# Attention of a hybrid decoder step on eight cores: prompt softmax steps placed by half page, mixing in four pieces, value weights as the stationary operand, nine raw buffers early

## The chip, the cores and the metric

One Trainium2 chip; the program runs on its 8 cores at once. Each core takes its own part of the rows and computes the whole trunk for them. The metric is the device time of the slowest core, in microseconds. Five engines are spoken of: TensorE (PE, with its weight loads as PEld), VectorE (DVE), ScalarE (ACT), GpSimd (POOL) and SyncE (SP), the last of which here only issues transfers.

## The reference, cut to what matters

Two layers: layer 0 mixes tokens by differential attention, layer 1 by trailing means; each is followed by a gated feed-forward layer. The change touches layer 0 alone, and there only the attention:

```python
up, us = rmsnorm(hp, mix_norm[i]), rmsnorm(hs, mix_norm[i])   # prompt 272 rows, samples 8 x 8 rows
q, k, v = diff_qkv(up, w_qkv[a])                              # 8 heads, two sub-heads of 128 for q and k, 256 wide v
...
s = jnp.einsum('bthjd,bshjd->bhjts', qf, k)
s = jnp.where(dist >= 0, s - slopes * dist, NEG_INF)
p = softmax(concat(scores)); a = p[:, :, 0] - lam * p[:, :, 1]
out = out + jnp.einsum('bhts,bshe->bthe', a, v)               # prompt: its own keys; samples: 2048 cached + 8 new
...
o = rmsnorm(o, subln_g) * (1.0 - lam_init)                    # per head
return o.reshape(b, t, D_MODEL) @ w_o
```

New keys and values are outputs too. D_MODEL is 2048, the cache has 16 pages of 128 positions a sample.

## The kernel before, in words

**Rows.** Each core holds R0 = 56 rows: the 8 rows of one sample and 48 prompt rows (its own 32, 15 that it looks back on and one more). Keys are computed for all KEYS = 280 tokens on each core. The prompt's values are not: the attention weights of a head are first multiplied with the normalised token rows x (the *mixing*, `x_half`), and the result, `mixed`, 8 heads by 56 rows for each of the 16 chunks of 128 features, is multiplied with the value weights (`v_half`). The same weights are multiplied with `xq`, the core's own tokens, for the new values.

**Precision.** Tensors are float32. The large products run as float32r: ScalarE writes a rounded copy of a weight half, `highs` (`split_hi`, L810), VectorE the remainder, `low` (`split_lo`, L1000), and TensorE multiplies with both. Tokens are stored so too, so that 112 columns are 56 rows rounded and 56 remainders. Smaller products are plain float32; each such matmul is two passes on TensorE, and the trace records each of the two.

**Stream and order.** All that is streamed is cut in units of 128 x 2048 numbers (1 MB), in two halves of 1024. `STREAM` lists weights ("w", u), cache pages ("p", n; 16 key pages, then 16 value pages) and tokens ("x", n). SyncE issues weights and tokens, POOL the pages, by an indirect transfer that looks up the page's rows. `_plan_slots` gives each item one of RAW = 7 raw buffers in turn, later more (`MORE_FROM`), whose memory other tensors hold until then; an issue waits until what the buffer held is used. Four `highs` buffers go around (SPLIT = 4), so the split of half n+4 stands right behind the work on half n. The order on ScalarE, VectorE and TensorE is one written list, walked by all three engines: `walk_queries`, `walk_keys`, `walk_values`. Each engine carries out its part of every entry, in order, with semaphores between them.

**Stages on the slowest core,** in us of the profiled span: query weights to 107, keys and key pages to 245, scores and softmax of the samples to 261.4, value pages to 388.7, value weights to 482.2, output weights to 540, then the feed-forward layers and the pooling mixer, which stream weights to the end.

**Value pages.** A page half is `page_half`: the two splits, then 4 matmuls (L1514) of a page's values with the sample's weights `probsT`. Beside the first eight pages stands the softmax of one prompt head each, in entries that several engines share: `prompt_score` (TensorE L1550 scores into bank 0 or 1; VectorE L1166 adds the distance bias, L1169 takes the maximum; ScalarE L915 exp), `prompt_weights` (VectorE L1174 reciprocal, L1178 `pick_w`), `prompt_turn` (TensorE L1557, L1560 multiply with `pick_w`, which subtracts the second sub-head and turns the result, all heads in bank 7; ScalarE L921 scales the rounded part; VectorE L1186 the remainder). After pages 9 and 13 follow two `x_half` each: per feature chunk a product (TensorE L1581, L1585 on banks 0 and 1 in turn), ScalarE L927 and VectorE L1194 into `mixed`.

**Value weights.** 16 units, two halves each, two units to a head. Tokens are stationary (112 columns), weights move (256 columns), in two banks: own tokens, and mixed ones. At a head's end two copies (`v_out`) and a fold (`v_fold`, L1614, plain float32 with a constant matrix) turn rows into columns and add the parts. `past_out` (L1523) turns the samples' result; `head_square`, `head_norm` and `head_split` normalise per head.

## Time and profile before

| | |
|---|---|
| Median of 3 runs | 1372.76 us (1372.18 to 1374.09) |
| The profiled execution's own time | 1363.19 us |
| Its span, slowest core (core 1) | 1361.3 us (8 cores: 1349.5 to 1361.3) |
| Mean granted TensorE clock of the cores | 0.923 to 0.930 |
| PE, DVE, ACT busy | 1093.7 us (80%), 972.9 us (71%), 824.5 us (61%) |
| Chain that ended last, by engine | PE 34%, DMA 31%, DVE 12%, issue 8%, ACT 8%, SP's queue 6% |
| HBM read | 387.47 MB, 286 GB/s with what is written |

Busy shares are means over stages that differ: the stages up to 540 us and those behind it have to be read apart. The chain is followed back from the last instruction; a share of it is time that the end depended on in this execution, not time that a change there would give back.

### The profile page before, as it was taken

To read this page: it belongs to the slowest core of one execution; us is meant where nothing else is said; L and a number is where in the kernel's file an instruction comes from. 1 tells how busy PE (TensorE), PEld (TensorE's weight loads), DVE (VectorE), ACT (ScalarE), POOL (GpSimd) and SP (SyncE) were. 2 spreads that over 40 slices of the span, in tenths; PEclk is the share of its full clock that TensorE was granted. 3 is DMA by queue.
4 is the path that set the end of the run, shared out by engine and by line. 5 is a ranking of instruction groups with operands and counts; after the bars stand their busy time and mean duration, and the time that the engine had idled before them with its cause. 6 is when DMAs were issued, how large, how long until landed. Compare 5 with 4: busy or idle time off the path is not lost.

```text
span 1361.3 us, 18476 instructions; the slowest of 8 cores (1349.5 to 1361.3 us)
## 1 busy us (share of the span) xinstructions
PE 1093.7 (80%) x5686; PEld 750.1 (55%) x5686; DVE 972.9 (71%) x1049; ACT 824.5 (61%) x991; POOL 129.6 (10%) x110
## 2 busy tenths in 40 slices
PE   5699998654999778999878787775899987778776
PEld 5399997433788656565545454443554544344333
DVE  6955553445755668899777777777699887768776
ACT  4545332322644456887777776664488877677664
POOL 0601111102100012000000000001200000000000
PEclk9699998765989998999999989997699999999999
DMA  9766685532585479999999999999899999999995
GB/s 283 245 233 237 228 259 162 161 121 89 192 287 210 167 241 346 348 333 344 340 341 346 332 346 346 335 347 331 306 333 348 332 347 344 334 347 337 346 346 192
DMA packets 54253, 390.16 MB, mean 287 GB/s; under 512 B 6208, under 2 KB 6224, under 8 KB 7216
## 3 DMA queue, kind: packets, MB, share of 16 engines
q1 hardware_dynamic: 49072, 354.09, 76.1%
q0 software_dynamic: 4944, 34.85, 7.8%
q8 instruction: 50, 0.82, 0.2%
q14 instruction: 43, 0.35, 0.1%
q10 hardware_dynamic: 144, 0.05, 0.0%
HBM read 387.47 MB, written 1.49 MB: 286 GB/s over the span
## 4 chain that ended last, share of the span: by engine, by line
PE 34%; DMA 31%; DVE 12%; issue 8%; ACT 8%; SPq 6%; POOL 0%; DVEq 0%; ACTq 0%; another core or an unknown queue 0%; POOLq 0%
DMA raw<-wdn 14%; DMA raw<-wgu 12%; PE ps L1374 12%; DVE low L1000 7%; PE ps L1437 7%; ACT highs L810 7%; SPq L703 5%; PE ps L1606 4%; PE ps L1514 2%; DMA raw<-wpool 2%; PE ps L1472 2%; DMA raw<-cache_v,rows_of_page 1%; PE ps L1581 1%; PE ps L1385 1%; PE ps L1351 1%
## 5 line engine op out<-in xcount | busy, mean ns | idle before, releaser
L1000 DVE TENSOR_TENSOR low<-raw,highs 128x1024 fp32r<-128x1024 f32 x700 | 852.4, 1264 | 278.7 <-ACT highs L810 277.0
L810 ACT ACTIVATE highs<-raw 128x1024 fp32r<-128x1024 f32 x700 | 704.6, 1051 | 298.1 <-DMA raw<-wdn 74.7
L1374 PE MATMUL ps<-highs,xs 128*112 128x512 f32 (+1 forms) x784 | 331.0, 422 | 98.9 <-DVE low L1000 74.0
L1374 PE MATMUL ps<-low,xs 128*112 128x512 f32 (+1 forms) x784 | 313.7, 400 | 0.0
L1374 PEld LDWEIGHTS ps<-highs,xs 128*112 128x112 f32 (+1 forms) x784 | 129.2, 165 | 260.9 <-issue 230.0
L1374 PE MATMUL ps<-highs,hid 128*112 128x512 f32 (+1 forms) x352 | 148.9, 423 | 57.7 <-DVE low L1000 57.2
L1374 PEld LDWEIGHTS ps<-low,xs 128*112 128x112 f32 (+1 forms) x784 | 130.2, 166 | 32.5 <-issue 1.9
L1374 PE MATMUL ps<-low,hid 128*112 128x512 f32 (+1 forms) x352 | 140.9, 400 | 0.0
L1374 PEld LDWEIGHTS ps<-highs,hid 128*112 128x112 f32 (+1 forms) x352 | 57.7, 164 | 136.8 <-issue 123.1
L1437 PE MATMUL ps<-xhi,highs 128*128 128x280 f32 x256 | 78.5, 307 | 0.1
L1437 PE MATMUL ps<-xhi,low 128*128 128x280 f32 x256 | 75.7, 296 | 0.0
L1437 PE MATMUL ps<-xlo,highs 128*128 128x280 f32 x256 | 75.6, 295 | 0.0
L775 POOL TENSOR_TENSOR hid<-hid,hid 128x224 fp32r<-128x224 f32 (+1 forms) x22 | 27.6, 1256 | 489.0 <-ACT hid L972 489.0
L1385 PEld LDWEIGHTS ps<-cst,rows 112*128 112x128 f32 (+1 forms) x512 | 65.2, 196 | 8.6 <-issue 4.7
L1385 PE MATMUL ps<-cst,rows 112*128 112x56 f32 (+1 forms) x512 | 63.8, 278 | 3.1 <-ACT rows L844 3.0
L1374 PEld LDWEIGHTS ps<-low,hid 128*112 128x112 f32 (+1 forms) x352 | 58.2, 165 | 14.2 <-issue 0.5
L844 ACT ACTIVATE rows<-ps 112x512 f32<-112x512 f32 (+1 forms) x60 | 35.4, 590 | 48.4 <-PE ps L1374 48.3
L1437 PEld LDWEIGHTS ps<-xhi,highs 128*128 128x128 f32 x256 | 49.5, 193 | 0.9 <-issue 0.5
L1437 PEld LDWEIGHTS ps<-xlo,highs 128*128 128x128 f32 x256 | 49.5, 194 | 0.3
L1437 PEld LDWEIGHTS ps<-xhi,low 128*128 128x128 f32 x256 | 49.4, 193 | 0.0
L764 POOL TENSOR_TENSOR sq<-h 128x224 f32<-128x224 f32 (+1 forms) x16 | 15.1, 946 | 310.8 <-DVE h L1056 291.7
L1374 PE MATMUL ps<-highs,xq 128*112 128x512 f32 x64 | 29.8, 465 | 17.3 <-DVE low L1000 17.3
(175 smaller groups left out, 1026.8 us busy)
## 6 DMA issues: line engine op xcount, KB each, us to landing
raw<-wgu SPq DMA_DIRECT2D x176, 1024.0 KB, 30.6
raw<-wdn SPq DMA_DIRECT2D x88, 1024.0 KB, 33.5
raw<-wkv SPq DMA_DIRECT2D x32, 1024.0 KB, 7.1
raw<-wq SPq DMA_DIRECT2D x16, 1024.0 KB, 13.2
raw<-wo SPq DMA_DIRECT2D x16, 1024.0 KB, 6.8
raw<-wpool SPq DMA_DIRECT2D x4, 1024.0 KB, 32.9
x_rows<-x SPq DMA_DIRECT2D x4, 560.0 KB, 9.2
raw<-x_units SPq DMA_DIRECT2D x2, 1024.0 KB, 7.4
```

The source lines that it names most:

```text
L703: sp.dma_start(raw[slot][:, :], weight(u) if kind == "w" else x_units[u]).then_inc(raw_full[slot], 16)
L764: pool.tensor_tensor(to, h, h, ALU.mult).then_inc(squared, 1)
L775: pool.tensor_tensor(hids[layer][:, at, r:2 * r], hid[:, 0:KG * r].rearrange("p (c t) -> p c t", c=KG), hids[layer][:, at, 0:r].bitcast(F3 ...
L810: act.activation(highs[(n - 1) % SPLIT][:, :], raw[slot][:, HALF * k:HALF * k + HALF], ACT.Copy)\
L844: act.activation(rows[n % 4][0:r, :], ps[block_bank(n)[0]][0:r, :], ACT.Copy).then_inc(y_out, 1)
L1000: dve.tensor_tensor(lo, raw[slot][:, HALF * k:HALF * k + HALF], hi.bitcast(F32), ALU.subtract)\
L1374: mm = pe.matmul(ps[bank][0:2 * r, :], stationary[:, c0 + c, :], w, start=(k == 0 and c == 0 and part == 0), stop=(k == last and c == KG - ...
L1385: mm = pe.matmul(out[:, at:at + r], rows[y % 4][0:2 * r, P * c:P * c + P], folds[l][0:2 * r, :], start=True, stop=True)
L1437: mm = pe.matmul(ps[b][:, 0:KEYS], w, rhs[:, c, :], start=(c == 0 and n == 0), stop=(c == DC - 1 and n == 2))
L1472: mm = pe.transpose(out[:, P * e:P * e + P], src[:, at:at + P], ident)
L1514: mm = pe.matmul(ps[2 + 2 * k + c][:, :], probsT[:, page, :], w, start=(page == 0 and part == 0), stop=(page == NPAGE - 1 and part == 1))
L1606: mm = pe.matmul(ps[bank][0:2 * R0, 0:VD], tokens, w, start=(c == 0 and part == 0), stop=(c == DC - 1 and part == 1))
```

## The change

- `prompt_score`, `prompt_weights` and `prompt_turn` become seven entries, `p_score`, `p_bias`, `p_exp`, `p_weights`, `p_turn`, `p_high` and `p_low`, each at a half page of its own (j counts 32 halves).
- The mixing stands in four pieces, after halves 20, 24, 28 and 31, on four banks. ScalarE also copies the own tokens `xq` into `mixed`, as its group 0.
- In `v_half` the weights are the stationary operand (128 columns). The moving operand is own and mixed tokens side by side: 224 columns against the rounded weights, 112 (the rounded tokens alone) against the remainders. `v_copy` and `v_add` add up the parts; the fold and the row copies are gone. The head norm is spread over units 12 to 14.
- Nine raw buffers are used from the first units to the first value page (`probs_at`, `turned_at`), by `MORE_FROM` and `LESS_FROM`; later the counts are 7, 9, 12 and 13 as others come free. The x tail comes through a raw buffer in the key stage and is split by ScalarE and VectorE, no longer by POOL.

```diff
-RAW, MORE = 7, 6
+RAW, MORE = 7, 7
...
-X_BEHIND = {9: 0, 13: 1}
+X_BEHIND = {10: 0, 13: 1}
+X_AFTER = {20: (0, 0), 24: (0, 1), 28: (1, 0), 31: (1, 1)}
+TAIL_KEY = 10
...
-MORE_FROM = {("w", U_V + 6): [PROB_SLOT, TURN_SLOT], ("w", U_WO + 8): FOLDED_SLOTS, ("w", U_WO + 10): [VALUE_SLOT],
-             ("w", U_WO + 12): [OWN_SLOT]}
+MORE_FROM = {("w", U_Q): [PROB_SLOT, TURN_SLOT], ("w", U_V + 8): [TURN_SLOT, QUERY_SLOT],
+             ("w", U_WO + 9): MIXED_SLOTS, ("w", U_WO + 12): [VALUE_SLOT]}
+LESS_FROM = {("p", NPAGE): [PROB_SLOT, TURN_SLOT]}
...
-    for page in range(NPAGE):
-        for k in range(2):
-            yield "page_half", (page, k)
-            yield from ahead(("p", NPAGE + page), k)
-            if k == 0 and page < H:
-                yield "prompt_weights", page
-                yield "prompt_turn", page
-            if k == 1 and page + 4 < H:
-                yield "prompt_score", page + 4
-        if page in X_BEHIND:
-            for k in range(2):
-                yield "x_half", (X_BEHIND[page], k)
-                yield from ahead(("x", X_BEHIND[page]), k)
-    yield "past_rows", 0
+    for j in range(2 * NPAGE):
+        yield "page_half", (j // 2, j % 2)
+        for h in range(H):
+            early = [("p_weights", 2 * h), ("p_turn", 2 * h + 2), ("p_high", 2 * h + 3), ("p_low", 2 * h + 4)]
+            late = [("p_score", 2 * h - 5), ("p_bias", 2 * h - 4), ("p_exp", 2 * h - 3)] if h >= 4 else []
+            for what, at in early + late:
+                if at == j:
+                    yield what, h
+        yield "ahead", 0
+        if j == 2 * NPAGE - 1:
+            yield "past_rows", 0
+        if j in X_AFTER:
+            yield "x_half", X_AFTER[j]
+            yield "ahead", 0
+    heads = {DC - 4: "head_square", DC - 3: "head_rate", DC - 2: "head_split"}
     for v in range(DC):
         yield "v_half", (v, 0)
-        yield from ahead(("w", U_V + v), 0)
+        yield "ahead", 0
...
         yield "v_half", (v, 1)
-        yield from ahead(("w", U_V + v), 1)
         if v % 2:
-            yield "v_out", h
+            yield "v_copy", v // 2
+        yield "ahead", 0
+        if v % 2:
+            yield "v_add", v // 2
...
+PX_BANKS = (0, 1, 6, 7)
+V_BANKS = ((0, 1), (6, 7))
...
+                    act.activation(mixed[:, first:first + KG, 0, :], xq[:, first:first + KG, :].bitcast(F32), ACT.Copy)\
+                        .then_inc(own_set, 1)
...
                     for c in range(first, first + KG):
-                        at = VD * (c - first)
-                        parts = highs[(half - 1) % SPLIT][:, at:at + VD], lows(slot, HALF * k + at, HALF * k + at + VD)
-                        for bank, tokens in ((own, xq[:, c, :]), (both, mixed[:, c, h, :])):
-                            for part, w in enumerate(parts):
-                                mm = pe.matmul(ps[bank][0:2 * R0, 0:VD], tokens, w, start=(c == 0 and part == 0),
-                                               stop=(c == DC - 1 and part == 1))
+                        tokens = mixed[:, c, 0:h + 2:h + 1, :]
+                        for j in range(2):
+                            out = ps[TURN["v", h, j][0]][:, 0:4 * R0].rearrange("p (g t) -> p g t", g=2)
+                            at = VD * (c - first) + P * j
+                            pe.matmul(out, highs[(half - 1) % SPLIT][:, at:at + P], tokens, start=(c == 0), stop=False)
+                            mm = pe.matmul(out[:, :, 0:R0], lows(slot, HALF * k + at, HALF * k + at + P),
+                                           tokens[:, :, 0:R0], start=False, stop=(c == DC - 1))
                     mm.then_inc(half_used, 1)
-                elif what == "v_fold":
-                    out, done = take((what, n))
-                    wait_free(pe, ("own", n))
-                    wait_free(pe, ("mixed", n))
-                    for f in range(4):
-                        mm = pe.matmul(out[:, R0 * f:R0 * f + R0], rows[n % 4][0:2 * R0, P * f:P * f + P],
-                                       folds[0][0:2 * R0, :], start=True, stop=True)
-                    mm.then_inc(done, 1)
```

Three places in the engines' programs. On VectorE, one page in the value-page stage, before (L1000 is the split of a half, L1186 the remainder of a turned head, L1174 and L1178 the next head's weights, L1166 and L1169 bias and maximum of a later head):

```order
L1000 TENSOR_TENSOR low2_121<-raw2_108,highs2_45 128x1024
L1174 RECIPROCAL small_135<-small_135 128x1
L1178 TENSOR_SCALAR pick_w1_103<-cst_133,small_135 128x48
L1186 SCALAR_TENSOR_TENSOR prompt_pT0_95<-ps7,small_135,prompt_pT0_95 128x48
L1186 SCALAR_TENSOR_TENSOR prompt_pT1_96<-ps7,small_135,prompt_pT1_96 128x48
L1186 SCALAR_TENSOR_TENSOR prompt_pT2_97<-ps7,small_135,prompt_pT2_97 32x48
L1000 TENSOR_TENSOR low2_121<-raw2_108,highs3_46 128x1024
L1166 SCALAR_TENSOR_TENSOR prompt_sc1_99<-cst_133,ps1 128x280
L1169 TENSOR_REDUCE small_135<-prompt_sc1_99 128x1
```

The same engine and stage after the change (L1035 splits, L1236 remainder, L1224 and L1228 weights, L1216 and L1219 bias and maximum):

```order
L1035 TENSOR_TENSOR low0_120<-raw0_106,highs3_46 128x1024
L1236 SCALAR_TENSOR_TENSOR prompt_pT0_92<-ps7,small_137,prompt_pT0_92 128x48
L1236 SCALAR_TENSOR_TENSOR prompt_pT1_93<-ps7,small_137,prompt_pT1_93 128x48
L1236 SCALAR_TENSOR_TENSOR prompt_pT2_94<-ps7,small_137,prompt_pT2_94 32x48
L1224 RECIPROCAL small_137<-small_137 128x1
L1228 TENSOR_SCALAR pick_w0_103<-cst_135,small_137 128x48
L1216 SCALAR_TENSOR_TENSOR prompt_sc2_101<-cst_135,ps0 128x280
L1219 TENSOR_REDUCE small_137<-prompt_sc2_101 128x1
L1035 TENSOR_TENSOR low1_121<-raw1_107,highs0_43 128x1024
```

The remainder of one head now stands ahead of the weights of a later head in the same half step, where before weights and remainder of one head followed each other; the bias of a later head stands in the same half step too.

On ScalarE, the same page before (L810 splits, L921 scales the rounded part of a turned head, L915 is exp):

```order
L915 ACTIVATE prompt_sc0_98,small_135<-prompt_sc0_98,small_135 128x280
L810 ACTIVATE highs2_45<-raw2_108 128x1024
L921 ACTIVATE prompt_pT0_95<-ps7,small_135 128x48
L921 ACTIVATE prompt_pT1_96<-ps7,small_135 128x48
L921 ACTIVATE prompt_pT2_97<-ps7,small_135 96x48
L810 ACTIVATE highs3_46<-raw2_108 128x1024
L915 ACTIVATE prompt_sc1_99,small_135<-prompt_sc1_99,small_135 128x280
```

And after (L842 splits, L957 scales, L951 is exp):

```order
L842 ACTIVATE highs0_43<-raw6_112 128x1024
L957 ACTIVATE prompt_pT0_92<-ps7,small_137 128x48
L957 ACTIVATE prompt_pT1_93<-ps7,small_137 128x48
L957 ACTIVATE prompt_pT2_94<-ps7,small_137 96x48
L951 ACTIVATE prompt_sc0_99,small_137<-prompt_sc0_99,small_137 128x280
L842 ACTIVATE highs1_44<-raw6_112 128x1024
L842 ACTIVATE highs2_45<-raw0_106 128x1024
```

Scaling and exp now stand together between two splits, and the next two splits follow each other, where before each split had one of them ahead.

On TensorE, the first chunk of a value-weight half before, one instruction each, output, stationary and moving operands named together, the size that of the output (`ps0` own, `ps6` mixed):

```order
L1606 MATMUL ps0<-highs0_43,xq_91 112x256
L1606 MATMUL ps0<-low3_122,xq_91 112x256
L1606 MATMUL ps6<-highs0_43,mixed_57 112x256
L1606 MATMUL ps6<-low3_122,mixed_57 112x256
L1606 MATMUL ps0<-highs0_43,xq_91 112x256
```

And after:

```order
L1659 MATMUL ps0<-mixed_58,highs0_43 128x224
L1660 MATMUL ps0<-mixed_58,low6_126 128x2x56
L1659 MATMUL ps1<-mixed_58,highs0_43 128x224
L1660 MATMUL ps1<-mixed_58,low6_126 128x2x56
L1659 MATMUL ps0<-mixed_58,highs0_43 128x224
```

The count of matmuls is the same; their outputs have 128 partitions for 112, and 224 or 2 x 56 columns for 256.

## Rows read from the trace of the kernel before

**Rows 1.** Windows of core 1: stretch, length, busy time (instructions), clock, DMA, GB/s.

```profile
core 1: us, PE busy (x) PEld busy (x) DVE busy (x) ACT busy (x) POOL busy (x), PEclk, DMA share, GB/s
261.40:345.50 84.10, 45.98 (x166) 29.93 (x166) 40.06 (x68) 25.16 (x51) 15.26 (x11) 0.62 0.31 102
345.50:388.70 43.20, 38.38 (x173) 30.19 (x171) 31.60 (x35) 28.71 (x36) 3.04 (x3) 1.00 0.65 215
388.70:482.20 93.50, 79.45 (x605) 77.53 (x606) 51.11 (x54) 41.95 (x59) 0.00 (x0) 0.93 0.62 212
540.00:900.00 360.00, 298.61 (x1193) 182.14 (x1194) 294.58 (x265) 266.86 (x299) 20.00 (x16) 0.98 1.00 341
```

**Rows 2.** Timeline at the end of the keys: start, us, instruction, idle time before.

```profile
208.43 0.94 POOL L744 DMA_INDIRECT raw<-cache_k,rows_of_page  x1 [9.47 <-PE ps L1437]
223.74 1.08 PE L1472 MATMUL ps<-cst,raw 128*128 128x128 f32 x4 [6.08 <-ACT keyT L896]
```

**Rows 3.** Chain of waits, 200 to 300 us: start, us, what.

```profile
211.21 10.70 DMA raw<-cache_v,rows_of_page
...
229.84 7.90 DMA raw<-cache_v,rows_of_page
...
288.60 1.06 PE ps L1557 x4
...
289.97 2.02 PE ps L1514 x4
```

**Rows 4.** Timeline of one value page, VectorE and ScalarE.

```profile
283.85 0.51 DVE L1166 SCALAR_TENSOR_TENSOR prompt_sc<-cst,ps 128x280 f32<-128x280 f32 x1
284.46 0.45 DVE L1169 TENSOR_REDUCE small<-prompt_sc 128x1 f32<-128x280 f32 x1
285.00 0.53 ACT L915 ACTIVATE prompt_sc<-prompt_sc,small 128x280 f32<-128x280 f32 x1 [2.51 <-DVE small L1169]
...
286.67 1.23 DVE L1000 TENSOR_TENSOR low<-raw,highs 128x1024 fp32r<-128x1024 f32 x1 [1.76 <-ACT highs L810]
...
287.81 0.16 DVE L1174 RECIPROCAL small<-small 128x1 f32<-128x1 f32 x1
288.14 0.31 DVE L1178 TENSOR_SCALAR pick_w<-cst,small 128x48 f32<-128x48 f32 x1 [0.18 <-DVE small L1174]
...
290.09 0.67 ACT L921 ACTIVATE prompt_pT<-ps,small 128x48 fp32r<-128x48 f32 x3 [3.52 <-PE ps L1560]
290.87 0.71 DVE L1186 SCALAR_TENSOR_TENSOR prompt_pT<-ps,small,prompt_pT 128x48 fp32r<-128x48 f32 x3 [2.42 <-ACT prompt_pT L921]
...
292.07 1.06 ACT L810 ACTIVATE highs<-raw 128x1024 fp32r<-128x1024 f32 x1 [1.31 <-PE ps L1514]
```

**Rows 5.** Timeline of the mixing, TensorE and ScalarE.

```profile
352.37 0.65 PE L1581 MATMUL ps<-prompt_pT,highs 128*128 128x448 f32 x2 [0.85 <-DVE mixed L1194]
...
353.75 0.57 PE L1581 MATMUL ps<-prompt_pT,highs 128*128 128x448 f32 x2
...
354.01 0.64 ACT L927 ACTIVATE mixed<-ps,gains 128x448 fp32r<-128x448 f32 x1 [1.76 <-PE ps L1585]
```

**Rows 6.** Chain of waits, a key unit and the value-weight stage.

```profile
200.11 1.55 PE ps L1437 x12
...
390.84 1.68 PE ps L1523 x16
...
406.29 1.07 PE ps L1614 x8
407.36 5.73 PE ps L1606 x48
...
416.04 1.07 PE ps L1614 x8
...
474.60 7.60 PE ps L1606 x48
```

**Rows 7.** Timeline of the first sums of squares (two recorded passes to a matmul).

```profile
20.99 4.66 PE L1414 MATMUL ps<-xsq,ones 128*128 128x224 f32 x23
```

More of the change, by code:

```diff
@@ L208, in walk_queries @@
                 yield "half", (key, k)
-                yield from ahead(("w", U_KV + key), k)
+                yield "ahead", 0
             yield "kv_out", key
@@ L233, in walk_keys @@
             if k % 2:
-                yield from ahead(("w", U_KV + i), k // 2)
+                yield "ahead", 0
         yield "kv_out", i
+        if i == TAIL_KEY:
+            yield "tail", 0
 def walk_values():
@@ L289, in walk_out, with halves_of @@
             yield from rest.get(n[2] - U_WO, [])
+def halves_of(what, n):
+    if what == "unit":
+        return [(("w", n[2]), 0), (("w", n[2]), 1)]
+    if what == "half":
+        return [(("w", U_KV + n[0]), n[1])]
+    if what == "quarter" and n[1] % 2:
+        return [(("w", U_KV + n[0]), n[1] // 2)]
+    if what == "page_half":
+        return [(("p", NPAGE + n[0]), n[1])]
+    if what == "x_half":
+        return [(("x", n[0]), n[1])]
+    if what == "v_half":
+        return [(("w", U_V + n[0]), n[1])]
+    return []
+ATTENTION = list(walk_queries()) + list(walk_keys()) + list(walk_values())
+HALVES = [half for what, n in ATTENTION for half in halves_of(what, n)]
+HALVES += [(("w", u), k) for u in range(U_WO, U_END) for k in range(2)]
+HALF_AT = {half: n for n, half in enumerate(HALVES)}
+AHEAD = itertools.count(2)
+ATTENTION = [("split", HALVES[next(AHEAD)]) if what == "ahead" else (what, n) for what, n in ATTENTION]
+assert next(AHEAD) == HALF_AT[("w", U_WO + 2), 0]
+PX_BANKS = (0, 1, 6, 7)
+V_BANKS = ((0, 1), (6, 7))
 TURN, SIGNAL = {}, {}
@@ L302, in turn @@
         count[bank] += 1
-        signals[bank] += use[0] not in ("own", "mixed")
+        signals[bank] += use[0] != "v"
         SIGNAL[use] = signals[bank]
@@ L1026, in rates @@
                 wait_free(dve, use)
+            def rates(key, use, width, count, eps, tiles=(ms, rate, newton)):
+                rate_start(key, use, width, count, eps, tiles)
+                rate_end(key, use, width, tiles)
             def norm(phase, layer, done):
```

306 lines of the change are left out of this document (159 added, 147 removed).

## The prediction, made before the changed kernel had run

> **What bounds the kernel now.** I read the stages first, from the windows view of the slowest core. From 540 us on the DMA share is 1.00 at 341 GB/s, with TensorE idle for 61 us and VectorE for 65 us of the 360: the feed-forward half waits for weights, and only an earlier start of it can move the end. The change touches what lies before. There the DMA share is 0.31, 0.65 and 0.62, no engine is busy all the time but each waits for the others in turn, and in the first 84.10 us of the value pages TensorE works 45.98 us at a granted clock of 0.62, so at the 1.2 GHz level for most of its work [rows 1]. Some forty 1 MB units (16 value pages, 2 of tokens, 16 of value weights, the first of the output weights) would need 40 x 3.07 = 123 us at 341 GB/s, of the 154 us that the terms below leave between 255 and 409, so the transfers need not hold the engines up, if slots come free.
>
> Then the chain of waits and the timelines of the places that the diff touches. At the end of the keys TensorE stands 6.08 us before its last transposes, and the chain passes through two value-page transfers: page 0 leaves at 211.21 and needs 10.70 us, the next leaves at 229.84 and needs 7.90 [rows 2, 3]. In the value pages each page of the first eight runs one head's softmax as one ring through four engines: bias and maximum on VectorE, exp on ScalarE 2.51 us after its last work, reciprocal and weights, a turn on TensorE, ScalarE's scaling, VectorE's remainder, and only then the next page half's split. ScalarE idles 3.52 and VectorE 2.42 us before their part of the turn, and VectorE 1.76 before a split [rows 4]. In the value-weight stage the chain is TensorE's own: 48 matmuls in 5.73 us, a fold of 8 passes in 1.07, and so on [rows 6].
>
> **The terms.** All are differences on the profiled execution, whose own time is 1363.19 at a span of 1361.3; the median of the runs is 1372.76, so I take the sum off the median.
>
> *A, key end.* With nine raw buffers value page 0 takes the buffer of key unit 13 instead of the one key page 11 held, so it can be issued where key page 14 now is, at 208.43, not at 211.21, and without a neighbour it should take the 7.90 that the lone one took: landing at 216.3 for 221.9 [rows 2, 3]. The second value page no longer waits for a key unit. The wait of 6.08 bounds this: 0 to -9 (the wait, and 3 us of the following transfer's). I take **-6**. The scores of the samples that follow keep their work: 0. The pool's two x-tail operations go to ScalarE and VectorE, one instruction each in a stage where both idle: 0.
>
> *C, value pages, 127.3 us now (84.10 + 43.20).* The softmax steps are spread, so that a head's exp, weights, turn and the two halves of the turned result stand in different half steps, one to three apart. Order of instructions fixes the ring that remains: VectorE's remainder of head h frees the bank in which head h+1 is turned, ScalarE's scaling of h+1 follows, behind it exp and the next split, behind that VectorE's split, and behind that its remainder of h+1. Prices: remainder .71; turn 1.37 (288.60 to 289.97 in the chain, at the lower clock level); scaling .67; exp .53; split 1.06; VectorE's split 1.23; six handoffs of .1 (284.46 + .45 to 285.00 is .09) [rows 3, 4]. Sum 6.2 us a page, 5.5 for the four pages that carry no exp; at the full clock level the turn is about .6 shorter, so 5.6 and 4.9. Four and four, and three halves before the first turn at VectorE's 1.23: 45.7 to 50.5; I take 49, since the rows there show the lower level [rows 1].
>
> The remaining 13 halves carry the mixing, 16 steps of 1.38 us (352.37 to 353.75) in four pieces of 5.5 [rows 5]. After a piece ScalarE has a last reduction (.64), a copy of own tokens of the same width (an estimate: .64), a split (1.06) and VectorE's split (1.23) before new work exists, with handoffs 3.9 us; three halves split ahead, at some 1.0 each (half of 2.02 [rows 3], taken at full level), cover 3.0 of that. Four halves then cost 5.05, a period 10.55, twice; the next has three halves, 5.5 + 3.9; then the last piece 5.5; before the first two halves 2.4. That is 38.4. The four banks keep TensorE from waiting for the reduction inside a piece (.85 before a step now [rows 5]); they are in the 1.38.
>
> Together 87.4 for 127.3: **-40**. Bounds: no idle on the busiest engine would give VectorE 36.6 us for the first part (19 splits of 1.23 and the heads' .16, .31, .71, .51, .45 [rows 4]) and TensorE 35 for the second: -56. With handoffs as dear as now, 8 us a page and 45 behind: -15.
>
> *D, value weights, 93.50 us now.* Removed: per head a fold (four plain float32 matmuls, recorded as 8 passes, 1.07 us [rows 6]) with its two row copies. A half still has 16 matmuls, with 128 stationary columns of weights and 224 or 112 moving ones, where it was 112 stationary and 256 moving. Nothing of float32r in the trace moves fewer than 256 columns, so the price is bounded. From below, by columns: 48 matmuls of 256 took 5.73, .119 each [rows 6], so .104 and .052, .156 for a pair. From above in the regular case, the spacing that 128 stationary columns show: 12 with 280 moving ones in 1.55, .129 each; but 16 plain float32 passes with only 8 moving columns still took 1.68, .105 each, and the folds' passes with 56 took .134 [rows 6]. The spacing hardly falls with the moving columns there, so I read it as a floor that loading the stationary side sets, and take .112 for either kind, .224 a pair. 32 halves x 16 x .112 = 57.3. From one fold to the next are 9.75 us now (406.29 to 416.04 [rows 6]), one head's four halves with its fold; eight of those leave 15.5 of the 93.50 for the rows of the past, the head norm and gaps. The norm is spread over three units in the change, so I keep 10 (bounds 6 and 15.5). 67.3 for 93.50: **-26** (bounds -18 and -40). ScalarE and VectorE need 1.06 and 1.23 a half, under TensorE's 1.79, so they hide; the new copies (v_copy, v_add) stand once per head behind the last half, on two pairs of banks in turn, and hide beside the next half's matmuls. Without that cover two copies a head at some .22 (ScalarE's three narrow ones took .67 [rows 4]) and as much on VectorE would cost 8 x .9 = 7 us.
>
> On the floor the Trainium skill has two sentences that pull apart. "TensorE: Matmul & The Clock Gate", section "LDWEIGHTS (loading the stationary operand)", gives a load time that goes by columns, P / 1.2 ns, thus an estimate of 107 ns for 128; the .105 above agrees. Its section "Back-to-back issue gap" gives an isolated gap that goes by moving columns, N / 2.4 + 2.5 ns at the full clock level, and by that a pair would cost an estimated 145 ns; it is the first rival's rule.
>
> *End.* From the last value unit's use (474.60 + 7.60 = 482.2) to the end are 879 us; I keep them, since the transfers bound nearly all of it [rows 1, 6]. Wo units that wait for the values to be stored have four others in flight ahead. Bounds +-4.
>
> **Sum:** -6 - 40 - 26 = **-72**; 1372.8 - 72 = **1301 us**.
>
> **Rivals.**
> Only columns count (first rival): a pair costs .156, 16 of them .156 x 8 = 1.25 a half, VectorE's 1.23 is as long, the stage is some 40 + 13: -40.5 for -26, so about **1286**. For it: .119 and .129 for 256 and 280 columns go in proportion. Against it: .105 a pass at 8 columns [rows 6]. (The Trainium skill's "Back-to-back issue gap", named above, speaks for this one.)
>
> Handoffs stay: the spread steps wait on each other across five engines, since every engine runs its list in order, and a page costs 8 us, not 6.2 and 5.5; the first part is 67.7, and TensorE stays at the lower level as it is now [rows 1]. 19 us worse: about **1320**. For it: waits of 1.8 to 3.5 us on three engines within one page [rows 4].
>
> Slower: the narrow float32r matmuls run at the rate of plain float32. Plain float32 with 224 moving columns shows 23 passes in 4.66, .203 a pass, two passes to a matmul [rows 7]: .405, and .224 (two floors) for 112 columns, so .63 a pair; 256 pairs are 161, plus 10: the stage takes 171, not 67.3, and the sum is +32: about **1405**. It decides from .224 + 72/256 = .505 a pair. For it: every float32r matmul of the trace has 256 moving columns or more, so no row excludes it; against it: from 280 to 256 columns the price falls in proportion [rows 6].
>
> The change does nothing: buffers early gain nothing and spreading only moves the same waits, while the value weights are held by something else: within 0.2% of now. Against it: the 93.50 has 79.45 of TensorE's own work, which the change shortens by any of the prices but the last [rows 1].
>
> **Chances.** Forecast .53, handoffs stay .20, columns alone .12, slower .12, nothing .03. The likeliest's own range is 1290 to 1316 (A, C and D each off by some half of their bounds, not together). For 8 in 10: 1284 (columns alone, nearly) to 1345 (handoffs stay with C and D near their poor bounds); outside are slower, nothing and tails, some .2. About 0.2% can be told from no change by a measurement of this kernel; so faster .85, same .03, slower .12.
>
> **What would show it.** A: no idle of several us on TensorE before its last key transposes. C: a stage of 83 to 95 us, pages of 5 to 6 us in the first part, mixing pieces of 5.5 with about 1 us of idle behind them. D: 16 matmuls in about 1.8 us, no folds, 67 us in all; spacings of 80 ns would be the first rival, of 300 the slower one. End: DMA share 1.00 some 70 us earlier. Wrong would be the prediction above all if a pair costs over .3 us, or if the transfers do not keep up with the shorter stages, which would show as TensorE and ScalarE waiting for weights before 410.

## The result, and the profile after

The changed kernel takes 1355.99 us (median of 4 runs, 1353.55 to 1361.40) against 1373.28 us of the kernel before on the same chip: a ratio of 0.988, interval 0.9847 to 0.9913. That is 17 us faster where 72 were forecast, outside the range of 1284 to 1345. The experiments ran on three other chips, on which the kernel before takes 1361.3, 1361.6 and 1361.8 us; on one of them, the second chip of the table below, the changed kernel, run again, has a ratio of 0.9896 (0.9866 to 0.9926).

Four pieces of the span show where the forecast went. Each number is the median over the cores, from the first to the last TensorE instruction of a stage (the value pages with their mixing). Where one die was disturbed, the other die alone is used.

| us | value pages begin | value pages | value weights | from there to the end |
|---|---|---|---|---|
| before | 257.9 | 127.2 | 93.3 | 876.3 |
| changed, first chip | 260.6 | 89.6 | 115.4 | 888.0 |
| changed, second chip | 259.4 | 87.8 | 110.0 | 874.5 |
| forecast difference | -6 | -40 | -26 | 0 |
| measured difference (second chip) | +1.5 | -39.4 | +16.7 | -1.8 |

These are medians over cores, while the ratio is that of the slowest core, and the kernel before was profiled on the first chip alone; so the columns do not add up to the ratio. The value pages came as forecast. The value weights went the other way by some 43 us, the key end by some 8. The last column moved by 12 in the first profile and was back in the second. Every other profile here has it at 873 to 880; it was profiled only once after the change on the first chip, so whether the 888 was chance or that chip is not shown. (The profiled execution of before, 1363.19, was 10 us under its median, that of after, 1361.40, 5 us above.)

The windows view of the slowest core after (core 6), in the columns of [rows 1], by the same stages: halves 0 to 20 of the value pages, mixing pieces, value weights, and a stretch of the transfer-bound part.

```profile
264.50:318.50 54.00, 42.00 (x181) 28.43 (x181) 36.60 (x69) 29.19 (x56) 9.23 (x9) 0.73 0.50 171
318.50:354.10 35.60, 32.42 (x157) 27.97 (x155) 29.32 (x33) 26.44 (x36) 2.43 (x2) 1.00 0.55 197
355.00:471.20 116.20, 115.85 (x549) 114.81 (x550) 49.44 (x58) 38.69 (x50) 0.00 (x0) 0.51 0.51 181
530.00:900.00 370.00, 304.56 (x1209) 187.41 (x1208) 296.30 (x261) 268.13 (x298) 20.84 (x18) 0.97 1.00 336
```

The third row is the finding. TensorE is busy 115.85 of 116.20 us, its weight loads 114.81, at a granted clock of 0.51, the 1.2 GHz level; in [rows 1] the stage had 0.93. VectorE and ScalarE are busy for less than half of it and the DMA share is 0.51, so no other engine and no transfer holds the stage.

The timeline of TensorE says when the clock fell. First the beginning of the stage, then a place 45 us later (start, us, instruction, idle time before).

```profile
354.97 0.34 PE L1659 MATMUL ps<-mixed,highs 128*128 128x224 f32 x1 [0.88 <-DVE mixed L1244]
355.15 0.22 PE L1660 MATMUL ps<-mixed,low 128*128 128x112 f32 x1
355.21 0.33 PE L1659 MATMUL ps<-mixed,highs 128*128 128x224 f32 x1
...
356.77 5.68 PE L1576 MATMUL ps<-cst,rows 128*128 128x8 f32 x32
...
399.88 0.51 PE L1659 MATMUL ps<-mixed,highs 128*128 128x224 f32 x1
400.19 0.32 PE L1660 MATMUL ps<-mixed,low 128*128 128x112 f32 x1
400.31 0.51 PE L1659 MATMUL ps<-mixed,highs 128*128 128x224 f32 x1
```

The first half's 16 matmuls run from 354.97 to 356.77: 1.80 us, .1125 each, the forecast's .112, and .225 for a pair of rounded weight and remainder. Behind them stand the 32 passes that turn the samples' result, with 8 moving columns each, 5.68 us. After those a pair takes .43 (399.88 to 400.31), nearly double. The windows around that turn, same columns as above:

```profile
355.00:356.80 1.80, 1.80 (x17) 1.80 (x17) 1.07 (x2) 1.23 (x2) 0.00 (x0) 1.00 0.20 55
356.80:362.30 5.50, 5.50 (x34) 5.50 (x34) 1.99 (x2) 1.06 (x1) 0.00 (x0) 0.62 1.00 387
362.30:440.00 77.70, 77.70 (x366) 77.70 (x366) 28.89 (x33) 24.80 (x32) 0.00 (x0) 0.50 0.53 188
```

The clock is full before the turn, falls within it and is at half for 78 us after it, with TensorE never idle.

At the key end the wait of 6.08 us of [rows 2] is gone, but there is a new one earlier. The chain of waits, and the row of TensorE's timeline at its end:

```profile
170.65 1.81 ACT x_tail L926
172.55 2.29 DVE x_tail L1180
174.91 12.92 DMA raw<-wkv
187.97 1.06 ACT highs L842
```

```profile
189.65 1.09 PE L1524 MATMUL ps<-cst,raw 128*128 128x128 f32 x4 [8.47 <-ACT keyT L932]
```

Key unit 13 takes the buffer of the x tail, so its transfer leaves only when VectorE has split the tail, behind key unit 10, and TensorE waits 8.47 us, on every core between 5.3 and 8.5. Value page 0, which takes the buffer of key unit 13, left at 223.70 where the forecast had 208.43 (217.3 to 224.0 over the cores). POOL's timeline says what it waited for: key unit 13's matmuls (L1489).

```profile
223.70 0.94 POOL L775 DMA_INDIRECT raw<-cache_v,rows_of_page  x1 [14.47 <-PE ps L1489]
```

In the value pages a later page now looks so (timeline, the rows that answer to [rows 4]):

```profile
293.30 0.62 PE L1610 MATMUL ps<-pick_w,prompt_sc 128*128 128x48 f32 x4 [1.69 <-DVE prompt_pT L1236]
294.25 0.67 ACT L957 ACTIVATE prompt_pT<-ps,small 128x48 fp32r<-128x48 f32 x3 [1.48 <-PE ps L1613]
...
297.73 0.71 DVE L1236 SCALAR_TENSOR_TENSOR prompt_pT<-ps,small,prompt_pT 128x48 fp32r<-128x48 f32 x3
...
298.70 0.62 PE L1610 MATMUL ps<-pick_w,prompt_sc 128*128 128x48 f32 x4 [2.52 <-DVE prompt_pT L1236]
```

From one turn to the next are 5.4 us (293.30 to 298.70), and what the turn waits for is VectorE's remainder of the head before: the ring of the forecast. ScalarE's 3.52 us of idle before the scaling is 1.48 here. Over the stage the seven spacings of the turns on this core lie between 5.4 and 6.9 us.

### The profile page after: what moved, and what is told of

Same layout as the page of the kernel before. It is cut to its first block, busy times and chain, and to the rows that moved or that the text cites. A ratio compares the mean times of both kernels' runs of the same rounds, so it can differ in the third digit from the quotient of the medians.

```text
span 1359.7 us, 18348 instructions; the slowest of 8 cores (1343.0 to 1359.7 us)
## 1 busy us (share of the span) xinstructions
PE 1121.9 (83%) x5622; PEld 784.9 (58%) x5622; DVE 968.5 (71%) x1058; ACT 824.6 (61%) x988; POOL 121.6 (9%) x108
## 4 chain that ended last, share of the span: by engine, by line
PE 36%; DMA 33%; DVE 10%; SPq 7%; issue 7%; ACT 7%; POOL 0%; DVEq 0%; ACTq 0%; POOLq 0%
DMA raw<-wdn 18%; PE ps L1427 13%; DMA raw<-wgu 12%; SPq L739 7%; DVE low L1035 6%; PE ps L1489 6%; PE ps L1659 6%; ACT highs L842 5%; DMA raw<-wkv 2%; PE ps L1660 2%; PE ps L1566 2%; PE ps L1524 1%; PE ps L1634 1%; PE ps L1438 1%; PE ps L1404 1%
## 5 line engine op out<-in xcount | busy, mean ns | idle before, releaser
L1035 DVE TENSOR_TENSOR low<-raw,highs 128x1024 fp32r<-128x1024 f32 x700 | 845.8, 1253 | 315.7 <-ACT highs L842 313.5
L842 ACT ACTIVATE highs<-raw 128x1024 fp32r<-128x1024 f32 x700 | 705.1, 1051 | 344.5 <-DMA raw<-wgu 80.4
L1427 PE MATMUL ps<-low,hid 128*112 128x512 f32 (+1 forms) x352 | 143.8, 409 | 0.0
L1659 PE MATMUL ps<-mixed,highs 128*128 128x224 f32 x256 | 108.3, 504 | 0.9 <-DVE mixed L1244 0.9
L1659 PEld LDWEIGHTS ps<-mixed,highs 128*128 128x128 f32 x256 | 84.1, 329 | 1.4 <-issue 1.4
L1660 PEld LDWEIGHTS ps<-mixed,low 128*128 128x128 f32 x256 | 84.1, 329 | 0.2 <-issue 0.2
L1660 PE MATMUL ps<-mixed,low 128*128 128x112 f32 x256 | 81.6, 319 | 0.0
L1489 PE MATMUL ps<-xhi,highs 128*128 128x280 f32 x256 | 77.9, 304 | 0.1
L1489 PE MATMUL ps<-xlo,highs 128*128 128x280 f32 x256 | 75.0, 293 | 0.0
L1489 PE MATMUL ps<-xhi,low 128*128 128x280 f32 x256 | 74.9, 293 | 0.0
L1524 PE MATMUL ps<-cst,raw 128*128 128x128 f32 x256 | 36.0, 281 | 16.5 <-ACT keyT L932 11.8
```

What stands on the lines that cost most here:

```text
L842: act.activation(highs[(n - 1) % SPLIT][:, :], raw[slot][:, HALF * k:HALF * k + HALF], ACT.Copy)\
L1035: dve.tensor_tensor(lo, raw[slot][:, HALF * k:HALF * k + HALF], hi.bitcast(F32), ALU.subtract)\
L1427: mm = pe.matmul(ps[bank][0:2 * r, :], stationary[:, c0 + c, :], w, start=(k == 0 and c == 0 and part == 0), stop=(k == last and c == KG - ...
L1489: mm = pe.matmul(ps[b][:, 0:KEYS], w, rhs[:, c, :], start=(c == 0 and n == 0), stop=(c == DC - 1 and n == 2))
L1524: mm = pe.transpose(out[:, P * e:P * e + P], src[:, at:at + P], ident)
L1659: pe.matmul(out, highs[(half - 1) % SPLIT][:, at:at + P], tokens, start=(c == 0), stop=False)
```

## The experiments

Ratios are to the kernel before on the same chip; a difference to the changed kernel is the difference to its 0.9896, times 1361. The changed kernel itself was run again on the second chip alone.

**The changed kernel again.** No edit.

> The changed kernel itself, as the common base of this set. Expected 1356 us within 3, with the value-weight stage at 110 to 116 us. It also tells how much the long transfer-bound part behind the value weights (884 to 891 us in the first profile of the changed kernel, 872 to 879 in that of before) varies from one execution to the next: if that was chance, it should come back nearer to 880.

Ratio 0.9896 (0.9866 to 0.9926); value weights 110.0 us, the transfer-bound part 874.5, not the 888 of the first profile.

**224 moving columns for the remainders too.** The edit:

```diff
-                            mm = pe.matmul(out[:, :, 0:R0], lows(slot, HALF * k + at, HALF * k + at + P),
-                                           tokens[:, :, 0:R0], start=False, stop=(c == DC - 1))
+                            mm = pe.matmul(out, lows(slot, HALF * k + at, HALF * k + at + P), tokens, start=False,
+                                           stop=(c == DC - 1))
```

> Only change: the remainders of the value weights are multiplied with the same 224 moving columns as the rounded weights, not with 112. The loads and the number of matmuls stay. Theory A (the time of a matmul is set by loading 128 stationary columns, .107 at the full clock level and .213 at half; with 224 and 112 moving columns the clock that is lost during the turn of the samples' result is not granted again): the clock comes back within some 10 us behind that turn, a pair costs .22, the stage 66 to 72 us for 110 to 116, the kernel about 45 us faster, 1311. Theory B (the narrow float32r matmuls are slow in themselves, by columns): 112 more columns cost more, a pair .5 to .6, the stage 130 to 155, 20 to 40 us slower. Theory C (the clock stays down because of something else in the stage, the loads or the pattern of banks): no change, 1356.

Ratio 0.9568 (0.9533 to 0.9603): 45 us faster than the changed kernel, with more work in the matmuls. The value weights take 71.5 us. Windows of core 4, from the stage's begin:

```profile
351.90:358.50 6.60, 6.57 (x59) 6.60 (x60) 3.12 (x3) 2.36 (x3) 0.00 (x0) 1.00 0.96 379
358.50:362.00 3.50, 3.50 (x20) 3.50 (x19) 0.99 (x1) 1.06 (x1) 0.00 (x0) 0.53 0.78 220
362.00:423.30 61.30, 57.24 (x475) 56.16 (x475) 43.64 (x55) 35.35 (x46) 0.00 (x0) 0.95 0.85 290
```

The clock falls here too, just behind the turn (0.53), but is back 3.5 us later. Theory A stands; B (narrow matmuls slow in themselves) and C (no effect of the moving columns) are refuted.

**The turn of the samples' result in unit 8.** The edit, for the turn and likewise for `past_set`:

```diff
-        if v == 0:
+        if v == 8:
             yield "past_out", 0
```

> Only change: the turn of the samples' result (32 plain float32 passes with 8 moving columns, 5.5 us, during which the clock fell) and the copy of its result stand in unit 8 of the value weights, not in unit 0. Theory A as far as it goes (the turn takes the clock, and the stage cannot win it back but can keep it): units 0 to 7 run at .107 a matmul, 29 us for 16 halves, the rest at .213; the stage some 87 us, 27 us faster. If the stage cannot even keep the clock (theory A2: 224 and 112 moving columns are too few by themselves), it falls soon after the stage begins and the time is as before within 3 us.

Ratio 0.9678 (0.9648 to 0.9708), 30 us faster than the changed kernel; the stage 82.7 us. Windows of core 3:

```profile
344.20:376.00 31.80, 31.80 (x286) 31.80 (x286) 22.47 (x26) 20.48 (x27) 0.00 (x0) 1.00 0.98 334
376.00:381.00 5.00, 5.00 (x34) 5.00 (x34) 1.29 (x2) 0.00 (x0) 0.00 (x0) 0.71 0.99 349
381.00:427.00 46.00, 43.45 (x233) 42.30 (x234) 24.48 (x31) 18.04 (x23) 0.00 (x0) 0.61 0.55 188
```

Until the turn the same matmuls, 224 and 112 columns, run at 1.00 for 32 us, 286 in 31.80, .111 each. Then the clock falls, and the mean is 0.61 to the end of the stage. So the stage keeps the clock that it has, and A2 is refuted. It does not win the lost clock back with its own matmuls, but the 0.61 holds a return. TensorE's timeline and the windows around it:

```profile
409.47 2.58 PE L1584 MATMUL ps<-sq,ones 128*128 128x336 f32 x4 [0.35 <-DVE sq L1297]
```

```profile
381.00:409.40 28.40, 28.12 (x132) 27.95 (x132) 11.77 (x15) 9.36 (x13) 0.00 (x0) 0.50 0.57 194
412.20:422.40 10.20, 8.86 (x80) 8.72 (x78) 6.85 (x9) 5.47 (x8) 0.00 (x0) 1.00 0.60 213
```

The four passes are the sums of squares of the head norm, with 336 moving columns; the full clock begins at 412.2, behind their end at 412.05. On seven of the eight cores of this run it came back within 1.4 us of their end, on one not within the stage. With the 224 and 112 columns alone it came back in no stretch.

**Tokens stationary again, without the fold.** The edit in `v_half`:

```diff
-                        tokens = mixed[:, c, 0:h + 2:h + 1, :]
...
+                        for j, g in enumerate((0, h + 1)):
+                            out = ps[TURN["v", h, j][0]][0:2 * R0, 0:VD]
+                            pe.matmul(out, mixed[:, c, g, :], highs[(half - 1) % SPLIT][:, at:at + VD],
+                                      start=(c == 0), stop=False)
...
```

> The value weights with tokens as the stationary operand again (112 columns) and 256 moving weight columns, in the order of the changed kernel, the fold of rows into columns left out, so that the values and all that follows from them are not the reference's. Theory A (the clock): 256 moving columns win the clock back behind the turn of the samples' result, a matmul costs .119, the stage 61 us and some 8 to 12 behind it, 70 to 75, the kernel 40 us faster than the changed one. If weights as the stationary operand had nothing to do with the lost clock, it stays at half here too and the stage takes over 110 us.

Ratio 0.9588 (0.9566 to 0.9611), 42 us faster than the changed kernel; the stage 71.8 us. Windows of core 1:

```profile
341.10:350.00 8.90, 8.89 (x61) 8.90 (x62) 3.10 (x3) 2.33 (x3) 0.00 (x0) 0.76 0.87 349
350.00:413.50 63.50, 59.49 (x489) 58.53 (x488) 43.33 (x54) 36.29 (x47) 0.00 (x0) 0.98 0.85 282
```

With 256 moving columns the clock comes back too. Of the two orientations, weights stationary with 224 columns for both parts and tokens stationary without its fold, neither is faster (71.5 and 71.8); this run leaves out the eight folds that the second would still need.

**The softmax steps back at one head a page.** Two runs. In the first, only the places:

```diff
-            early = [("p_weights", 2 * h), ("p_turn", 2 * h + 2), ("p_high", 2 * h + 3), ("p_low", 2 * h + 4)]
-            late = [("p_score", 2 * h - 5), ("p_bias", 2 * h - 4), ("p_exp", 2 * h - 3)] if h >= 4 else []
+            early = [("p_weights", 2 * h), ("p_turn", 2 * h), ("p_high", 2 * h), ("p_low", 2 * h)]
+            late = [("p_score", 2 * h - 7), ("p_bias", 2 * h - 7), ("p_exp", 2 * h - 7)] if h >= 4 else []
```

> Only change: the prompt softmax steps of a head stand again as before, weights, turn and both halves of the turned result behind the first half of page h, scores, bias and exp behind the second half of the page four earlier; mixing, buffers and value weights stay as changed. If the spread is what shortened the value pages from 127 to 89 us, the stage takes 108 to 115 us again (the first eight pages near 9 us each) and the kernel is 20 to 26 us slower than the changed one. If most of the gain came from the mixing in pieces or the earlier pages, less than 8 us.

Ratio 1.0008 (0.9996 to 1.0020), 15 us slower than the changed kernel, and value pages of 103.7 us: less than the 20 to 26 us and the 108 to 115 expected. In the second run the split of the half four ahead stands before the steps too, as it did:

```diff
         yield "page_half", (j // 2, j % 2)
+        yield "ahead", 0
         for h in range(H):
...
-        yield "ahead", 0
```

> As the run with the softmax steps put back, and the split of the half four ahead standing before them again, as in the kernel before; mixing, buffers and value weights as changed. There the softmax steps alone, put back, made the value pages 103.7 us of 89.3, so the order of split and steps is left to carry part of the 127 of the kernel before. If it does: 112 to 118 us and 8 to 14 us more than that run. If the rest of the difference is the mixing and the x tail that GpSimd no longer splits (beside it two VectorE splits took 8.88 us in the kernel before): 103 to 106.

Ratio 1.0104 (1.0066 to 1.0143), 28 us slower than the changed kernel; value pages 117.8 us. Windows of core 2 of the changed kernel, of the first and of the second run, halves 0 to 20 and then the mixing pieces:

```profile
263.10:316.00 52.90, 39.41 (x183) 26.65 (x183) 36.66 (x69) 30.16 (x57) 10.16 (x10) 0.82 0.55 185
316.00:351.40 35.40, 32.23 (x156) 27.76 (x154) 29.34 (x34) 25.42 (x35) 0.94 (x1) 1.00 0.52 183
```

```profile
256.50:325.00 68.50, 49.42 (x182) 32.18 (x181) 35.93 (x69) 28.51 (x57) 10.62 (x10) 0.65 0.38 131
325.00:360.60 35.60, 32.42 (x156) 28.05 (x156) 29.24 (x34) 26.06 (x36) 2.35 (x2) 1.00 0.57 205
```

```profile
261.10:343.00 81.90, 49.31 (x181) 32.34 (x180) 37.15 (x69) 29.51 (x57) 8.79 (x10) 0.63 0.29 102
343.00:378.70 35.70, 32.50 (x156) 28.07 (x156) 29.36 (x34) 25.90 (x35) 1.28 (x2) 1.00 0.58 221
```

The mixing stands still at 35.4 to 35.7; the first part goes from 52.9 to 68.5 to 81.9. VectorE's and ScalarE's work is nearly the same in all three, so the order alone makes the 29 us, about half by the places and half by whether the next split stands before or behind the steps; TensorE's clock falls along, from 0.82 to 0.65 and 0.63.

**Mixing on two banks.**

```diff
-PX_BANKS = (0, 1, 6, 7)
+PX_BANKS = (0, 1, 0, 1)
```

> Only change: the mixing on banks 0 and 1 in turn again, in its four pieces. If the four banks are worth the .85 us that a step waited before, a piece of four steps takes 7 instead of 5.5 and the value pages 5 to 7 us more. If ScalarE's and VectorE's reductions hide behind the next product anyway: within 1.5 us.

Ratio 0.9946 (0.9920 to 0.9972), 7 us slower than the changed kernel; the value pages take 96.5 us, not 87.8, more than the 5 to 7 expected. A step waits .90 us for VectorE's reduction, as [rows 5] showed .85:

```profile
318.43 0.65 PE L1634 MATMUL ps<-prompt_pT,highs 128*128 128x448 f32 x2 [0.90 <-DVE mixed L1244]
```

**The key stage: the tail one unit earlier, the tail at unit 13, eight buffers.** Three edits, each alone:

```diff
-        if i == TAIL_KEY:
+        if i == TAIL_KEY - 1:
             yield "tail", 0
```

> Only change: the split of the x tail on ScalarE and VectorE stands behind key unit 9, not 10. The tail's raw buffer is then free for key unit 13, whose transfer left at 174.91 and landed 12.92 us later while TensorE waited 8.47 us. If that buffer is what the wait hung on, the transfer leaves some 12 us earlier, the idle stretch of 8 us at 181 to 190 goes, the keys end 8 to 10 us earlier and the kernel is 8 to 10 us faster. If the key stage is bound by other transfers, another wait takes its place and less than 3 us are gained.

```diff
-TAIL_KEY = 10
+TAIL_KEY = 13
```

> Only change: the x tail is loaded and split with key unit 13, not 10. By the rule of the buffers key units 14 and 15 then follow key pages 6 and 8 instead of key units 11 and 12, and key unit 13 follows key unit 10 instead of the tail. If the wait of the changed key stage comes from a key unit whose buffer waits for another late user (with the tail split one unit earlier the 8 us wait only moved to 195 us and to key unit 14), the idle stretches of 5 to 9 us before the key transposes go, the value pages begin 7 to 10 us earlier and the kernel gains as much. If the key stage is held by the transfers' own speed, under 3 us.

```diff
-MORE_FROM = {("w", U_Q): [PROB_SLOT, TURN_SLOT], ("w", U_V + 8): [TURN_SLOT, QUERY_SLOT],
+MORE_FROM = {("w", U_Q): [TURN_SLOT], ("w", U_V + 8): [TURN_SLOT, QUERY_SLOT],
...
-LESS_FROM = {("p", NPAGE): [PROB_SLOT, TURN_SLOT]}
+LESS_FROM = {("p", NPAGE): [TURN_SLOT]}
```

> Only change: eight raw buffers early, not nine. Then key units 13, 14 and 15 follow key pages 4, 6 and 8 and value pages 0 and 1 follow key pages 10 and 11. If nine buffers as such brought value page 0 forward, this loses 3 to 6 us against the changed kernel. If it is the place of the users that counts, it gains 5 to 10 us, with one buffer less.

The tail one unit earlier: 0.9872 (0.9847 to 0.9896), not to be told from the changed kernel. The wait moved on: key unit 14, which takes the buffer of unit 11, leaves at 185.59, and TensorE waits 5.23 us at 200. The chain, and TensorE's row:

```profile
185.59 12.77 DMA raw<-wkv
198.50 1.06 ACT highs L842
```

```profile
200.18 1.09 PE L1524 MATMUL ps<-cst,raw 128*128 128x128 f32 x4 [5.23 <-ACT keyT L932]
```

The tail at unit 13: 0.9888 (0.9867 to 0.9908), the same again, though single waits are at most 4.4 us and on four cores at most 2.4. The value pages begin at 260.6, spread over 254.7 to 266.8, where 7 to 10 us earlier were expected. The expectation left out that by the same rule of the buffers value page 0 now follows the x tail itself: it left at 216.2 to 225.8, no earlier than in the changed kernel. From 130 us to the value pages TensorE stands idle for 12 to 19 us in all, against 12 to 20, so the waits became smaller and more. What sets each of the small ones was not settled.

Eight buffers: 0.9856 (0.9834 to 0.9877), some 5 us faster than the changed kernel by the medians, the intervals overlapping; but the value pages begin at 253.1 and on no core later than 256.4, against 255.6 to 262.4. Key units 13 to 15 there follow key pages, which are used early, and value page 0, which follows key page 10, leaves near where the forecast had put it, at 209 (POOL's timeline, core 2), with a wait of some 3 us left for TensorE (core 1):

```profile
209.09 1.28 POOL L775 DMA_INDIRECT raw<-cache_v,rows_of_page  x1 [0.30 <-issue]
```

```profile
218.45 0.63 PE L1524 MATMUL ps<-cst,raw 128*128 128x128 f32 x4 [3.05 <-ACT keyT L932]
```

So for the begin of the value pages it is the place of the users in the ring of buffers that counts, not the number of buffers; in the whole time the gain is not shown.

**Both mends, and the turn in four pieces.** First 224 columns with eight buffers; then, on top, the turn of the samples' result as four groups of 8 passes behind the halves of units 1 and 2:

```diff
-        if v == 0:
-            yield "past_out", 0
+        if v in (1, 2):
+            yield "past_out", 2 * v - 2
...
         yield "v_half", (v, 1)
+        if v in (1, 2):
+            yield "past_out", 2 * v - 1
...
-                    for f in range(DC):
+                    for f in range(KG * n, KG * n + KG):
```

> Two edits together: 224 moving columns for the remainders too, and eight raw buffers early. The first alone was 47 us faster than the changed kernel on this chip, the second 9. They lie in different stages before the transfer-bound part, so they should add: 1292 to 1297 us. If the transfers cannot keep up with the shorter stages, less than 5 us come on top of the first.

> As the run with both edits, and the turn of the samples' result (32 passes with 8 moving columns) cut into four pieces of 8 passes behind the first four halves of units 1 and 2. If the clock falls because the turn is one long stretch of few moving columns, it now stays at 1.00 through the stage; the stage takes 64 to 66 us for 71, the kernel 5 to 7 us less than with both edits. If it falls all the same, no difference.

The first: 0.9533 (0.9484 to 0.9582), 1300.8 us, 3 us under the 1303.8 of the 224 columns alone; by the interval the second edit does not show in the total, where 1292 to 1297 was expected. The second: 0.9511 (0.9466 to 0.9557), 1297.6 us, the lowest of all, though against the first inside the interval and less than the 5 to 7 us expected. The clock shows the difference. Core 0 with the turn in one piece, then in four:

```profile
345.30:350.00 4.70, 4.70 (x43) 4.70 (x43) 3.12 (x3) 2.36 (x3) 0.00 (x0) 1.00 0.68 220
350.00:355.00 5.00, 5.00 (x27) 5.00 (x26) 0.00 (x0) 0.35 (x1) 0.00 (x0) 0.54 0.95 282
355.00:365.00 10.00, 10.00 (x82) 10.00 (x81) 6.08 (x8) 5.33 (x8) 0.00 (x0) 0.89 1.01 315
```

```profile
345.00:355.00 10.00, 9.98 (x89) 10.00 (x90) 5.62 (x6) 5.79 (x8) 0.00 (x0) 1.00 0.85 272
355.00:365.00 10.00, 10.00 (x92) 10.00 (x92) 5.64 (x8) 4.54 (x6) 0.00 (x0) 1.00 0.98 310
365.00:412.10 47.10, 42.55 (x372) 41.73 (x370) 35.05 (x44) 28.23 (x36) 0.00 (x0) 1.00 0.90 324
```

In one piece the clock fell within or just behind the turn on four of cores 0 to 5, in four pieces on none of them; the stage is 68.4 us for 70.7, with 64 to 66 expected. On the two cores that kept 1.00 through the whole stage (0 and 5) it is 67.1.

## Why the prediction was wrong, point by point

**D is the step that failed**: "32 halves x 16 x .112 = 57.3". The .112 was right at full clock (.1125 in the first half, .111 over 286 matmuls before the late turn), and where the clock was kept through the whole stage it takes 67.1 us, with 224 columns for both parts, where the forecast had 67.3. But the price was taken at one clock level for the whole stage, and the other level was not priced. The turn of the samples' result, which stands behind the first half, cost the clock in the kernel before as well; there 256 moving columns won it back soon, so that the 0.93 of [rows 1] gave no warning. Windows of the kernel before around its turn, core 1:

```profile
390.00:395.00 5.00, 4.99 (x39) 4.93 (x38) 4.12 (x5) 1.75 (x3) 0.00 (x0) 0.83 0.95 293
395.00:400.00 5.00, 5.00 (x24) 5.00 (x25) 0.29 (x1) 0.94 (x1) 0.00 (x0) 0.50 1.02 323
400.00:405.00 5.00, 5.00 (x44) 5.00 (x42) 2.87 (x3) 2.50 (x4) 0.00 (x0) 0.99 1.00 339
```

Five us at 0.50, then 0.99. With 224 and 112 columns it stayed at half: .213 a matmul, and 109 to 116 us. On three of the eight cores of the first profile it came back some 90 us later, between 444 and 449, each time within 2.3 us of the end of the head norm's four passes with 336 columns; on five it did not come back before the stage ended. That two runs, with wider moving operands in either orientation, bring the stage to 71.5 and 71.8, and a third, which only moves the turn, to 82.7, shows the clock as the cause. The sign that the prediction named for being wrong, a pair over .3 us, came (.43), by this mechanism, which none of its rivals held. What makes the chip grant the clock again was not measured. The Trainium skill, "TensorE: Matmul & The Clock Gate", section "HAM oscillation — how this bites in real kernels", ties the fall of the clock to stretches in which TensorE idles. In this case TensorE was busy for 115.85 of 116.20 us and the clock stayed at the lower level, so the measurement decides: busy was not enough here.

That the moving columns do not set the spacing here held: a pair costs .225 with 224 and 112 columns, and in the run with 224 for both no more (14 matmuls from 352.22 to 353.79 on its core 4, .112 each). By the Trainium skill, "TensorE: Matmul & The Clock Gate", section "LDWEIGHTS (loading the stationary operand)", the load of 128 columns takes an estimated 107 ns; the trace agrees at full clock (.1125), while at half clock the spacing was .213. The first rival (columns alone) is out: it wanted .156 a pair at full clock, and .225 was measured; the estimated 145 ns for a pair did not come either. The slower rival is out too: narrow float32r matmuls are not slow in themselves.

**A failed too**, by 8 us: "value page 0 takes the buffer of key unit 13" is true, but the issue "at 208.43" that was concluded from it came at 223.70. The step followed only the two value pages in the ring of buffers, not the key units ahead of them. Of these, unit 13 waits for the x tail, 14 for unit 11 and 15 for unit 12. With eight buffers, where all three and value page 0 follow key pages, the page left at 209.

**The x tail was priced at 0 in both places, and was not.** In the key stage the split takes ScalarE and VectorE 1.81 and 2.29 us ahead of the transposes' copies, and TensorE waits 1.9 us there on every core, besides the wait for unit 13 behind it. In the value pages of the kernel before it had cost more, a thing my reading overlooked. VectorE's timeline, then POOL's:

```profile
322.68 8.88 DVE L1000 TENSOR_TENSOR low<-raw,highs 128x1024 fp32r<-128x1024 f32 x2 [1.65 <-ACT highs L810]
```

```profile
325.19 5.29 POOL L739 TENSOR_TENSOR x_tail<-tail_in,x_tail 32x2048 fp32r<-32x2048 f32 x1 [0.15 <-POOL x_tail L737]
```

Two splits of 1.23 [rows 4] took 8.88 us while POOL worked on the tail: 6.4 us lost. Most of it stood in the way: on every core TensorE waits 9.1 to 9.5 us before its next turn, and 3.2 before the turns on either side. The Trainium skill, "SBUF — State Buffer", section "SBUF: two separate sides", says that VectorE with two inputs and GpSimd share a port that one of them locks for its whole instruction; these two rows agree, and no run here separated the port from other causes.

**C came out in its sum**, -40 forecast, -38 and -39 measured, and in both its parts: 51.4 us for the first 21 halves (49 and 2.4) came as 52.9 and 54.0, 36.0 for the pieces as 35.4 and 35.6. Its pages did not come out one by one. Those with an exp took 5.4 to 6.3 us on the slowest core (forecast 5.6 to 6.2), those without 5.8 to 6.9 (forecast 4.9 to 5.5), so the exp did not lengthen them, and that the errors cancelled in the sum was luck. Since the new stage was built up from its own ring, the cost of the x tail fell out of it without being named. The gain splits so: some 15 from the places of the steps and 14 from the order of steps and split (103.7 and 117.8 us with them put back), some 9 from the rest, in which the 6 of the tail lie. That leaves some 3 there for the pieces and the banks together, while in the changed stage the four banks alone are worth 9; so their worth hangs on the order around them. The rival that handoffs stay is out.

**The end** held: 874.5 us for 876.3 on the second chip. With 224 columns for both parts, eight buffers and the turn in pieces the sum comes near the forecast after all: 64 us under the kernel before (1297.6 for 1361.8) where 72 had been forecast.

## What to carry to other kernels

A price per matmul belongs to a clock level, so write the level beside it and ask of each changed stage whether it would win the clock back after the thing that loses it; the stage here kept a clock for 32 us that the same matmuls did not win back in 78. In this load-bound stage 112 more moving columns cost nothing, and they were worth 45 us. When buffers go around in a ring, follow every transfer in it, with what its buffer held before, not only the one that is to come earlier.

## What the runs showed of the hardware that was not expected

- TensorE at half clock for 78 us without a gap in its work (0.50 granted, 77.70 us busy of 77.70), with matmuls of 224 and 112 moving columns behind loads of 128; the same matmuls ran 32 us at 1.00 when the clock was not lost before.
- In the runs with 224 and 112 columns, where the lost clock came back within the stage, it did so behind four passes with 336 moving columns (412.05 their end, 412.2 the return, on core 3 of the run with the late turn).
- The clock fell in the 32 passes with 8 moving columns in a row (1.00 before, 0.62 in their 5.5 us); among matmuls of 224 columns it fell there on four of cores 0 to 5, and with four groups of 8 on none of them.
- VectorE operations with two inputs took over three times their time beside a POOL copy and subtraction (8.88 us for two of 1.23).
